# A decoder block's opening on h without its shift: the scale half of w_ada first, two w_in units kept raw, c spread by TensorE

## What was changed

The opening no longer waits for the shift. c arrives as one row and TensorE spreads it over the partitions by a product with a row of ones. All eight scale chunks of w_ada are loaded first, then the eight shift chunks. Units A and B are multiplied with h without shift; for tile 1 they are multiplied with x that is not yet normalised, and the result is scaled afterwards by VectorE (four tiles) and GpSimd (four). The results lie raw in SBUF. When the shift is known, 64 one-column products with the same weights give it as a bias (`bias_u`), which `glu0` adds. h with shift is then built in place for tiles 0 and 1, for the short-convolution products. Units 1, 2 and 3 are laid out in halves; unit 3 comes early, to the slot CWO, and sc(1) of tiles 0 and 1 is moved to the opening. The gains move from GpSimd to VectorE. The diff follows, cut to its core, in the order schedule, TensorE, ScalarE, VectorE, GpSimd, SyncE, host layout; of the removed lines only the schedule's and a few others are shown.

```diff
     s.append(("open",))
-    for r in range(2):
-        for j in range(2):
-            s.append(("glu", j, r))
-    u(2, 0)
-    u(3, 0)
-    u(2, 1)
+    sc(0, 0, [("glu0", 0, 0), ("glu0", 1, 0)])
     s.append(("sq1", 2))
-    u(3, 1)
-    sc(0, 0, [("st1", 2), ("h1", 2)])
-    sc(0, 1)
-    s.extend([("xsh", 0), ("stap",)])
+    sc(0, 1, [("glu0", 2, 0), ("glu0", 3, 0)])
+    s.extend([("sc_g", 1, 0), ("st1", 2), ("sc_v", 1, 0), ("h1", 2), ("sc_b", 1, 0)])
+    s.extend([("sc_g", 1, 1), ("sc_v", 1, 1), ("sc_b", 1, 1), ("rescale",), ("xsh", 0)])
     u(0, 2)
-    s.append(("sq1", 3))
-    for j in range(1, 4):
-        u(j, 2)
+    s.extend([("sq1", 3), ("glu0", 0, 1), ("glu0", 1, 1)])
+    u(1, 2)
+    s.append(("stap",))
+    u(2, 2)
+    s.extend([("glu0", 2, 1), ("glu0", 3, 1)])
+    u(3, 2)
     s.extend([("st1", 3), ("h1", 3)])
     conv(0)
...
-    for r in range(NR):
+    for r in range(2, NR):
...
+SC_SLOT = ("E", "CWO", "B")
...
+        raw = [[f32ap(O_H + (t * S + 2 * TU) * 2, TU) for t in range(8)],
+               [f32ap(O_ST + t * 2048, TU) for t in range(4)] + [f32ap(O_CSQ + t * 2048, TU) for t in range(4)]]
...
+            def half(s, kt, blk):
+                o = (blk // 2) * 2048 + kt * 256 + (blk % 2) * 128
+                return slot[s][:, o:o + 128]
...
+            def spread_c():
+                w.wait_ge(*at("crow"))
+                w.wait_ge(*at("one_row"))
+                for q in range(2):
+                    group(take(q, ("cs", q)), [(one_row, crow[:, q * 512:(q + 1) * 512])], ("cs", q))
+            def stream(k):
                 w.wait_ge(*at("w8h", 0, k // 4))
...
+                for r in range(2):
+                    w.wait_ge(*at("g1", r, k))
+                    for blk in range(4):
+                        key = (("ub", "ua")[blk % 2], blk // 2, r)
+                        out = take(r * 4 + blk, key) if k == 0 else bank[r * 4 + blk]
+                        lt = slot["A"][:, k * 512 + blk * 128: k * 512 + (blk + 1) * 128]
+                        mm = e.matmul(out, lhsT=lt, rhs=hk(k, r), start=(k == 0), stop=(k == KD - 1))
+                        if k == KD - 1:
+                            mm.then_inc(*done(key))
+            def bias_u():
+                out = take(7, ("bu",))
+                w.wait_ge(*at("shb"))
+                for t in range(8):
+                    for k in range(KD):
+                        lt = slot["A"][:, k * 512 + t * 128: k * 512 + (t + 1) * 128] if t < 4 else half("B", k, t - 4)
+                        mm = e.matmul(out[:, t:t + 1], lhsT=lt, rhs=shb[:, k:k + 1], start=(k == 0), stop=(k == KD - 1))
+                mm.then_inc(*done(("bu",)))
...
             def opening():
+                spread_c()
                 st1(0, 7)
...
+                st1(1, 6)
                 for k in range(KD):
...
+                    stream(k)
+                for r in range(2):
+                    for j in (2, 3):
+                        for i, name in enumerate(("ub", "ua")):
+                            w.wait_ge(*at("w8h", 1, j - 2))
+                            group(next_bank((name, j, r)), w8half("B", (j - 2) * 2 + i, r), (name, j, r))
+                bias_u()
...
+                    w.wait_ge(*at("w8h", 2 + n // 4, n % 4 // 2))
+                    group(next_bank((kind, j, r)), w8half(SC_SLOT[n // 4], n % 4, r), (kind, j, r), rows=("h1", r))
...
+            def scaled(k, r):
+                w.wait_ge(*(at("xhat", r, k) if r == 0 else at("x", r, k // 4)))
+                w.wait_ge(*at("gm1", k))
+                e.activation(out=hk(k, r), in_=xstk(k, r), func=AF.Identity, scale=gm[:, k:k + 1]).then_inc(*sig_of("h_act", ("g1", r, k)))
+            def raw_tile(t, r):
+                key = (("ub", "ua")[t % 2], t // 2, r)
+                w.wait_ge(*at("mm_" + key[0], *key[1:]))
+                e.activation(out=raw[r][t], in_=psum(*key), func=AF.Identity).then_inc(
+                    *sig_of("raw_act", ("raw" if r == 0 else "raw0", t, r), ("freed",) + key))
...
+                for q in range(2):
+                    w.wait_ge(*at("mm_cs", q))
+                    e.activation(out=cact[:, q * 512:(q + 1) * 512], in_=psum("cs", q), func=AF.Silu).then_inc(
+                        *sig_of("csilu", ("cact",), ("freed", "cs", q)))
                 w.wait_ge(*at("vecs"))
...
+                for r in range(2):
+                    for k in range(0, KD, 2):
+                        sq1_tile(k, r)
+                    rstd1(r)
                 for k in range(KD):
...
+                    scaled(k, 0)
+                    scaled(k, 1)
+                for t in range(8):
+                    raw_tile(t, 0)
                 for k in range(KD):
+                    w.wait_ge(*at("mm_ua", 3, 0))
                     h1_tile(k, 0)
...
+                    if k % 2 == 1:
+                        raw_tile(4 + k // 2, 1)
+                for k in range(KD):
+                    w.wait_ge(*at("mm_ua", 3, 1))
+                    h1_tile(k, 1)
+            def glu0(j, r):
+                i = n_glu["i"] % 2
+                n_glu["i"] += 1
+                if i in old_u:
+                    w.wait_ge(*at("u", *old_u[i]))
+                old_u[i] = (j, r)
+                w.wait_ge(*at("bu"))
+                w.wait_ge(*at("raw", 2 * j, r))
+                e.activation(out=sig[i], in_=raw[r][2 * j], func=AF.Sigmoid, bias=bu[:, 4 + j:5 + j]).then_inc(*sig_of("sigm", ("sig", j, r)))
...
+            def dot(name, k, col, n):
+                w.wait_ge(*at("wada", name, k))
                 w.wait_ge(*at("cact"))
...
+                if n > 1:
+                    w.wait_ge(*at("dot_n", n - 2))
+                else:
+                    w.wait_ge(*at("mm_cs", 1))
+                e.scalar_tensor_tensor(out=junk[n % 2], in0=wada[k], scalar=1.0, in1=cact, op0=ALU.mult, op1=ALU.mult,
+                                       accum_out=mod[:, col:col + 1]).then_inc(*sig_of("dot", (name, k), ("dot_n", n)))
...
+            def gain(k):
+                w.wait_ge(*at("dot_sc", k))
+                w.wait_ge(*at("bp1"))
+                e.scalar_tensor_tensor(out=gm[:, k:k + 1], in0=mod[:, 8 + k:9 + k], scalar=vcol(C_G1 + k), in1=bp1[:, k:k + 1],
+                                       op0=ALU.mult, op1=ALU.add).then_inc(*sig_of("gain", ("gm1", k)))
+            def shift(k):
+                w.wait_ge(*at("dot_sh", k))
+                e.tensor_tensor(out=mod[:, k:k + 1], in0=mod[:, k:k + 1], in1=vecs[:, C_BADA + k:C_BADA + k + 1], op=ALU.add).then_inc(
+                    *sig_of("modul", ("sh1", k)))
...
+            def raw_tile(t, r):
+                key = (("ub", "ua")[t % 2], t // 2, r)
+                w.wait_ge(*at("mm_" + key[0], *key[1:]))
+                w.wait_ge(*at("rs1", r))
+                e.tensor_tensor(out=raw[r][t], in0=psum(*key), in1=rs1[r], op=ALU.mult).then_inc(
+                    *sig_of("raw_dve", ("raw", t, r), ("freed",) + key))
...
+            def bias_u():
+                w.wait_ge(*at("mm_bu"))
+                t2 = bank[in_bank["bu",]][:, 0:8].rearrange("p (j t) -> p t j", t=2)
+                e.tensor_tensor(out=bu[:, 4:8], in0=t2[:, 0, :], in1=vecs[:, C_BGLU + 4:C_BGLU + 8], op=ALU.add).then_inc(
+                    *sig_of("bias_u", ("bu_b",)))
+                e.tensor_tensor(out=bu[:, 0:4], in0=t2[:, 1, :], in1=vecs[:, C_BGLU:C_BGLU + 4], op=ALU.add).then_inc(
+                    *sig_of("bias_u", ("bu",), ("freed", "bu")))
...
+                e.scalar_tensor_tensor(out=bp1, in0=vecs[:, C_BADA + 8:C_BADA + 16], scalar=1.0, in1=vecs[:, C_G1:C_G1 + 8],
+                                       op0=ALU.add, op1=ALU.mult).then_inc(*sig_of("setup", ("bp1",)))
+                for r in range(2):
+                    for k in range(1, KD, 2):
+                        sq1_tile(k, r)
                 for k in range(KD):
                     xhat(k, 0)
+                w.wait_ge(*at("mod0"))
                 for k in range(KD):
+                    dot("dot_sc", k, 8 + k, k)
+                    gain(k)
+                for t in range(4):
+                    raw_tile(t, 1)
+                for k in range(KD):
+                    if k < 4:
+                        xhat(k, 1)
+                    dot("dot_sh", k, k, KD + k)
                     if k > 0:
...
+                        shift(k - 1)
+                shift(KD - 1)
+                w.wait_ge(*at("sh1", KD - 1))
+                e.tensor_copy(out=shb, in_=mod[:, 0:8]).then_inc(*sig_of("modul", ("shb",)))
+                for k in range(4, KD):
+                    xhat(k, 1)
+                bias_u()
+            def glu0(j, r):
+                i = n_glu["i"] % 2
+                n_glu["i"] += 1
+                w.wait_ge(*at("raw", 2 * j + 1, r))
+                w.wait_ge(*at("sig", j, r))
+                w.wait_ge(*at("bu"))
+                e.scalar_tensor_tensor(out=upad[:, j * UW + 32 + r * TU: j * UW + 32 + (r + 1) * TU], in0=raw[r][2 * j + 1],
```

(164 more changed lines are left out.)

61 lines of the change are left out of this document (19 added, 42 removed), and 3 rows, old and new, of tables (LOAD_AFTER, SEMS).

## The computation

```python
mod = silu(c) @ w_ada + b_ada                       # per sequence, 6 x 1024
sh1, sc1, gt1, sh2, sc2, gt2 = split(mod, 6)
h = rmsnorm(x, norm1_g) * (1 + sc1) + sh1           # (2048, 1024)
conf_in, sc_in, gate_in = split(h @ w_in, [1024, 2560])
u_a, u_b = split(conf_in + b_glu, 2)
u = u_a * sigmoid(u_b)                              # GLU
u = silu(layernorm(causal_dwconv31(u) + conf_dw_b)) # Conformer branch
g_b, g_c, v = split(sc_in, 3)
v = g_b * causal_dwconv3(g_c * v)                   # short-convolution branch
ga, gb = split(sigmoid(gate_in + b_gate), 2)
x = x + gt1 * ((ga * (u @ conf_w_out + conf_b_out) + gb * (v @ sc_w_out)) @ w_o)
h2 = rmsnorm(x, norm2_g) * (1 + sc2) + sh2          # then a dense SwiGLU of width 2816
out = rmsnorm(x + gt2 * ffn(h2), final_g)
```

## Baseline

| what | value |
|---|---|
| median of three runs | 966.18 us |
| profiled execution | 966.97 us |
| span of its slowest core (core 0) | 965.4 us |
| TensorE busy, share of the span | 894.6 us, 93% |
| VectorE, ScalarE, GpSimd busy | 490.8, 292.6, 38.3 us |

### One profiled run, no edit

One profiled execution on the slowest core, in us unless ns is written; L12 is line 12 of the kernel. 1 busy time (PEld: TensorE's weight loads), 2 busy tenths in 40 slices (PEclk: granted clock), 3 DMA queues, 4 the chain that ended last, 5 costly groups with the idle time before them and its releaser, 6 DMA issues.

```text
span 965.4 us, 13393 instructions; the slowest of 8 cores (953.9 to 965.4 us)
## 1 busy us (share of the span) xinstructions
PE 894.6 (93%) x4416; PEld 398.9 (41%) x4416; DVE 490.8 (51%) x876; ACT 292.6 (30%) x437; POOL 38.3 (4%) x67
## 2 busy tenths in 40 slices
PE   1578989999899999999998999999999999999993
PEld 0133434444344344444443444444444444444441
DVE  2835735667765566755764232381114521135576
ACT  2444465646322322224662111101110011100252
POOL 0421010000000000000000000000000000000000
PEclk9589989999999999999999999999999999999997
DMA  8964466552456464262411433131122211110036
GB/s 268 289 172 131 90 134 119 109 117 53 110 161 200 150 194 115 83 128 64 81 29 41 102 77 66 17 71 33 33 44 44 43 33 33 34 33 1 1 121 228
DMA packets 39810, 92.98 MB, mean 96 GB/s; under 512 B 4416, under 2 KB 25152, under 8 KB 35392
## 3 DMA queue, kind: packets, MB, share of 16 engines
q1 hardware_dynamic: 34704, 60.57, 20.6%
q0 software_dynamic: 5040, 31.57, 18.4%
HBM read 106.78 MB, written 8.39 MB: 119 GB/s over the span
## 4 chain that ended last, share of the span: by engine, by line
PE 76%; DMA 11%; DVE 5%; issue 3%; ACT 3%; SPq 1%; POOL 1%; DVEq 0%; ACTq 0%; POOLq 0%
PE ps L475 74%; DMA arena<-wada 7%; PE ps L527 2%; DMA arena<-w 2%; DVE arena L874 1%; DMA arena<-xc 1%; SPq L1248 1%; DVE ps L992 1%; DMA arena<-cb 1%; DVE arena L943 0%; ACT arena L767 0%; POOL arena L1175 0%; DVE arena L1103 0%; DVE arena L947 0%; SPq L1240 0%
## 5 line engine op out<-in xcount | busy, mean ns | idle before, releaser
L475 PE MATMUL ps<-arena 128*128 128x512 bf16 x3840 | 848.3, 384 | 53.5 <-DVE arena L856 16.2
L475 PEld LDWEIGHTS ps<-arena 128*128 128x128 bf16 x3840 | 378.4, 99 | 521.9 <-issue 81.5
L1064 DVE TENSOR_TENSOR arena<-ps,arena 128x512 bf16<-128x512 f32 x88 | 60.7, 691 | 225.2 <-PE ps L475 210.8
L793 ACT ACTIVATE arena<-ps 128x512 f32<-128x512 f32 x88 | 52.2, 596 | 294.1 <-PE ps L475 294.0
L1090 DVE SCALAR_TENSOR_TENSOR arena<-ps,arena 128x512 f32<-128x512 f32 x128 | 96.0, 750 | 50.0 <-PE ps L475 46.6
L992 DVE SCALAR_TENSOR_TENSOR ps<-arena 128x256 f32<-128x256 f32 x96 | 41.5, 432 | 31.0 <-DMA arena<-wada 24.9
L767 ACT ACTIVATE arena<-arena 128x512 bf16<-128x512 f32 x64 | 35.6, 617 | 66.7 <-DVE arena L1090 49.4
L754 ACT ACTIVATE arena<-ps,arena 128x512 f32<-128x512 f32 x32 | 22.0, 687 | 66.8 <-PE ps L475 43.5
L759 ACT ACTIVATE arena<-ps,arena 128x512 f32<-128x512 f32 x32 | 22.0, 687 | 49.3 <-PE ps L475 46.5
L1033 DVE SCALAR_TENSOR_TENSOR arena<-ps,arena 128x512 f32<-128x512 f32 x32 | 24.0, 749 | 19.0 <-PE ps L475 18.8
L1170 POOL DMA_DIRECT2D arena<-w x22 | 11.7, 534 | 539.7 <-PE ps L475 470.4
(11 more groups left out here) (71 smaller groups left out, 347.8 us busy)
## 6 DMA issues: line engine op xcount, KB each, us to landing
arena<-w POOLq DMA_DIRECT2D x22, 1024.0 KB, 8.6
arena<-wada SPq DMA_DIRECT2D x96, 128.0 KB, 3.1
arena<-arena SPq DMA_DIRECT2D x64, 130.0 KB, 2.9
arena<-xc SPq DMA_DIRECT2D x8, 1024.0 KB, 9.8
arena<-wada SPq DMA_DIRECT2D x16, 512.0 KB, 16.7
arena<-xc SPq DMA_DIRECT2D x4, 2048.0 KB, 9.2
outT<-arena SPq DMA_DIRECT2D x32, 256.0 KB, 2.5
arena<-wd POOLq DMA_DIRECT2D x8, 768.0 KB, 7.4
```

The source lines that it names most:

```text
L475: mm = e.matmul(out, lhsT=lt, rhs=rh, start=(i == 0), stop=(i == n - 1))
L793: e.activation(out=sg[i], in_=psum("gg", j, r), func=AF.Silu).then_inc(*sig_of("silu_g", ("sg", j, r), ("freed", "gg", j, r)))
L1064: e.tensor_tensor(out=tile(abuf[g % 2], j - FGROUPS[g][0], r), in0=psum("gv", j, r), in1=sg[i], op=ALU.mult).then_inc(*sig_of("ff_out", (" ...
```

## Timing with the edit

New time over old: 1.008, so slower.

The changed kernel takes 971.8 us against 966.3 us for the kernel before: a ratio of 1.008, with a 95% interval of 1.0051 to 1.011. The profiled execution took 971.25 us, 969.7 us on its slowest core (core 6).

The account below looks back on a forecast made before the run. TensorE was taken as bounded in the opening by what feeds it, with VectorE setting the pace after the change. An 11 us earlier start and the following stretch gave 966.2 - 12 = 954 us, range 944 to 963 us.

Parts of the forecast that it names:

- from there it is nearly full, so what the opening gains is what the kernel gains: TensorE after its 2.2 us wait for the third tile's h, past 93.2 us: nearly full, so the opening's gain carries through.
- 12 us as the worth of the opening: Opening up to the short-convolution products: they start near 70 us, 11 us ahead of 81.0; 12 us taken off in all.
- The stream: Streamed products on unit A in the opening: end near 46 us, 11 us earlier than the 57.3 us before.
- unit B: Products following the stream without the 5.8 us wait: end at about 61 us instead of 79.6 us.
- the shift: VectorE drains four raw tiles, then does eight products and four normalisations, about 13 us: shift whole near 64 us.
- the bias group: 64 one-column matmuls after the shift: up to 64 weight loads of 0.110 us, 7 us.
- 1 us taken off for the crowded stretch: Next 96 products lie back to back, saving most of 2.2 us; ScalarE and VectorE are crowded, so 1 us is taken off.
- such a wait in view for tile 3 alone: Tile 3's x queued behind the fourth w_in unit, part of the case of about 970 us.
- The rival that was named: Crowded stretch starves the third and fourth tiles' h by more than the 11 us won: about 970 us; slower, chance 0.04.

## Looking back

### Why the prediction was wrong

**The main cause.** The change takes 48 short-convolution products from between the second and the third convolution into the opening. Between those convolutions the one input buffer is refilled by sixteen copies, and with a 1 MB weight load on the DMA engines at the same time the refill takes 21 us. Before, 22.6 us of products hid it; after, 12.0 us, so the third convolution waits 9.0 us on the slowest core (8.0 us on the mean of the eight) and then runs at a mean granted clock of 0.78, 9.06 us instead of 7.11 us. With that one load moved behind the third convolution, and nothing else, the refill took 13.3 us, the wait fell to 1.2 us, and the ratio to the kernel before went from 1.008 to 0.9989 (0.9972 to 1.0006): 965.2 us, so the whole loss was gone. With the load left where it was and 48 other products put ahead of the third convolution the wait went as well (ratio 1.0015). Neither brought the gain of 12 us that was forecast; why not is the second step below.

**The step that failed: "from there it is nearly full, so what the opening gains is what the kernel gains".** The prediction took TensorE's full stretch behind the opening as a fixed block of work that only starts earlier. But a part of the opening's gain was borrowed from that stretch, and the products taken out were the cover of a transfer. That nobody waited for the copies before the change did not mean that they had room: 22.6 us of cover for a refill that took some 20 us then, with the same load beside it. The prediction has no term for this; it cost 10.3 us on the mean of the eight cores, 8.0 us of waiting and 2.3 us of a slower convolution.

**The second step that failed: 12 us as the worth of the opening.** Its first half was right and even too cautious. The stream ended at 47.6 us (46 forecast), unit B at 61.4 us (61), the shift was whole at 62.0 us (64); the bias group took 1.74 us where 7 us were allowed, its one-column products costing 27 ns each, and the short-convolution products began 16.9 us earlier than before on the slowest cores, 14.0 us on the mean of the eight, not 11 us. What failed is the end of that step, 1 us taken off for the crowded stretch: of the 14.0 us a lead of 7.5 us was left at the first convolution, so the crowd took 6.5 us. Tile 2's h came no earlier than before: it was whole at 97.0 us on the mean of the eight cores, against 94.1 us. Its x is asked for later, at 64.9 us against 58.7 us (means), because the change lets it wait for the third weight unit, where it waited for the second; the prediction had such a wait in view for tile 3 alone. TensorE can use the time until tile 2 only with work that is there, and the 48 products are that work. With them put back in their old place the first convolution started at 113.8 us (111.2 us before the change), and the ratio to the kernel before was 1.0048 (971.3 us), with no wait left at the third convolution. So the earlier start alone is worth nothing here.

**What held tile 2.** Not one late operation alone. With the squares of tile 2 moved ahead, the 4.6 us wait for them vanished, and h of tile 2 was whole only 0.6 us sooner (96.2 us on the mean of the eight cores). On the slowest core of that run VectorE was never idle for as long as 1 us between 74.6 and 105 us, which fits a limit by its amount of work; but just ahead of it VectorE had stood idle for 7.6 us, waiting for ScalarE, as in the changed kernel. The runs do not separate VectorE's work, its waits for ScalarE and the later request for tile 2's x. To ask for that x ahead of the third unit was not tried; the DMA engines were at nine tenths over the first 72 us, so it would probably have taken that time from other loads.

**The rival that was named**, a crowded stretch that starves the third and fourth tiles' h, about 970 us, was right about the time and half right about the place: the crowd took 6.5 us of the 14.0 us, and the refill, with the slower convolution behind it, 10.3 us. The refill was not thought of.

**What stays open.** With the load moved, the lead over the kernel before is 4.1 us at the end of the fourth convolution and 0.9 us at the end (means of eight cores). Some 3 us go in what follows, the gates above all: between 200 and 345 us TensorE waits 6.3 us, against 4.0 us before. VectorE waits for w_ada chunks there, 16.0 us between 200 and 340 us against 13.7 us (19.3 us against 10.4 us on the slowest core, but less than before on three others); whether that is the cause, and why it grew, was not tried.

### What to carry to other kernels

Before work is moved forward out of a full stretch, look at what that work hides: for every single buffer that is refilled by DMA, compare the refill (issue time, landing, and what else is on the DMA engines) with the products left between its last reader and its next one. A start that is made earlier is worth only as much as there is work to do until the next input arrives; follow that input's own chain, from the request that it stands behind, before counting the gain.

### What the runs showed of the hardware

The sixteen copies within SBUF, 2.13 MB, keep the DMA engines mostly at eight to nine tenths for 13.3 us when alone and need 21 us beside a 1 MB load, though SyncE issued the copies and GpSimd the load. The Trainium skill, "DMA: Bandwidth & Descriptors", section "Issuing engines are not separate DMA queues", says that transfers of all issuing engines run on the same 16 DMA engines and interleave. By that, the trace agrees: 13.3 us against 21 us.

A VectorE operation of 0.68 us took 1.74 us while GpSimd multiplied two SBUF tensors. VectorE's timeline in the kernel after, and GpSimd's:

```profile
90.62 2.48 DVE L964 TENSOR_TENSOR arena<-arena 128x512 f32<-128x512 f32 x4
...
93.94 1.74 DVE L964 TENSOR_TENSOR arena<-arena 128x512 f32<-128x512 f32 x1
95.61 1.75 DVE L1090 SCALAR_TENSOR_TENSOR arena<-arena 128x512 f32<-128x512 f32 x1
...
99.20 0.69 DVE L1097 TENSOR_TENSOR arena<-ps,arena 128x512 bf16<-128x512 f32 x1 [0.17 <-DVE arena L1093]
```

```profile
93.71 6.44 POOL L1325 TENSOR_TENSOR arena<-arena 128x512 f32<-128x512 f32 x4
```

The four products on GpSimd are the rescaling of tile 1's raw results, and it stretched the last normalisation of tile 2 by 1.1 us. The last line shown on VectorE, which reads one of its two operands from PSUM, took 0.69 us although GpSimd was still multiplying. The Trainium skill, "GPSIMD Engine Reference", section "Specifications", says that GpSimd's interfaces to SBUF are shared with VectorE and that VectorE instructions with two SBUF inputs contend with it for them. By that, the trace agrees: 1.74 us against 0.62 us each for the four before.
